# The compression's inner sums in eight pieces, one in each turn of eight groups

### What is the reference?

```python
def compress(kv, pe, w1, w2):
    S = kv.shape[1]
    nc = (S - CMP_LEN) // CMP_STRIDE + 1
    idx = np.arange(nc)[:, None] * CMP_STRIDE + np.arange(CMP_LEN)[None, :]
    blocks = kv[:, idx] + pe[None, None, :, None, :]
    hid = jax.nn.gelu(jnp.einsum('bnlgd,ldf->bngf', blocks, w1))
    return jnp.einsum('bngf,fd->bngd', hid, w2)
```

### Which lines change?

`hidden` is now a step with a number. Each of eight pieces sums 4 of the 32 places for keys and values (8 products) into two banks of its own. The pieces stand within the fifth to the twelfth turn, after the projection of that turn's group, where all 64 products stood ahead of the fifth turn. VectorE copies the first piece to SBUF and adds each later one to it. `cubic`, `product` and `compress` move from the fifth, sixth and seventh turn to the thirteenth, fourteenth and fifteenth. The steps of the index selection are spread over 20 turns where they were spread over 19.

```diff
@@ -214,6 +214,7 @@
     OFF[_name] = _at
     _at += _n
 X0 = META
+PIECES = 8
 CROSSINGS = ((META - 1, META, META), (META + P - 1, META + P, META + P))
 TAIL = range(DC + 5)
 LEVEL_FILL = (2, 2, 2, 2, 1, 1, 2)
@@ -747,13 +748,13 @@
                 steps += [("dots", t, hp) for hp in range(4)] + [None, ("mask", t, 0)]
                 steps += [("round", t, x) for x in range(8)] + [("select", t, 0)]
 
-            before = [[("windows", 0, 0)], [("windows", 0, 1)], [("windows", 1, 0)], [("windows", 1, 1)],
-                      [("hidden", 0, 0)]]
-            within = [[], [], [], [], [("cubic", 0, 0), ("cubic", 1, 0)], [("product", 0, 0), ("product", 1, 0)],
-                      [("compress", 0, 0), ("compress", 1, 0)]]
-            within += [[] for _ in range(len(jobs) - len(within))]
+            before = [[("windows", 0, 0)], [("windows", 0, 1)], [("windows", 1, 0)], [("windows", 1, 1)]]
             n = len(jobs) - len(before)
             before += [[s for s in steps[x * len(steps) // n:(x + 1) * len(steps) // n] if s] for x in range(n)]
+            within = [[] for _ in range(4)] + [[("hidden", x, 0)] for x in range(PIECES)]
+            within += [[("cubic", 0, 0), ("cubic", 1, 0)], [("product", 0, 0), ("product", 1, 0)],
+                       [("compress", 0, 0), ("compress", 1, 0)]]
+            within += [[] for _ in range(len(jobs) - len(within))]
             for was, then_ in zip(before, within):
                 then_ += [("gather", t, hp) for what, t, hp in was if what == "dots"]
             lay.jobs = list(zip(before, jobs, within))
@@ -1240,17 +1241,18 @@
                     turn(g)
 
 
-            def hidden(lay):
-
-                banks = [work.take(pe, lay.name, "hidden", kv) for kv in range(2)]
+            def hidden(lay, piece):
+
+                banks = [work.take(pe, lay.name, "hidden", piece, kv) for kv in range(2)]
                 pe.wait_ge(dve_ready, lay.name, "windows", 1)
                 pe.wait_ge(cmp_w1_in, lay.name, 1)
-                for l in range(32):
+                own = range(32 // PIECES * piece, 32 // PIECES * (piece + 1))
+                for l in own:
                     for kv in range(2):
                         i = mm(banks[kv][:, 0:30], lay.cmp_w1[lay.half[kv], l, :], lay.wins[kv][:, l // 8, l % 8, :],
-                               l == 0, l == 31)
-                        if l == 31:
-                            i.then_inc(*hidden_summed.mark(lay.name, kv))
+                               l == own[0], l == own[-1])
+                        if l == own[-1]:
+                            i.then_inc(*hidden_summed.mark(lay.name, piece, kv))
 
             def compress(lay, kv):
                 w2, hd = w2_sb[2 * lay.i + kv], lay.hid[kv][3]
@@ -1286,7 +1288,7 @@
             second_steps = {}
 
             def second_layer(lay):
-                second_steps.update(hidden=lambda *_: hidden(lay), compress=lambda kv, _: compress(lay, kv),
+                second_steps.update(hidden=lambda x, _: hidden(lay, x), compress=lambda kv, _: compress(lay, kv),
                                     dots=lambda t, x: index_dots(lay, t, x), mean=lambda: branch_mean(lay))
                 for g in lay.lead:
                     turn(g)
@@ -2396,16 +2398,25 @@
                     if g:
                         i.then_inc(*dve_ready.mark(name, "windows", kv))
 
+                def hidden(piece, _):
+                    for kv in range(2):
+                        x, bank = lay.hid[kv][0], work.of(name, "hidden", piece, kv)[:, 0:30]
+                        dve.wait_ge(hidden_summed, name, piece, kv)
+                        if piece == 0:
+                            i = do.tensor_copy(x, bank)
+                        else:
+                            dve.wait_ge(dve_step, name, "hidden", piece - 1, kv)
+                            i = do.tensor_tensor(x, x, bank, ALU.add)
+                        i.then_inc(*dve_step.mark(name, "hidden", piece, kv))
+                        work.empty((name, "hidden", piece, kv), dve_step, name, "hidden", piece, kv)
+
                 def cubic(kv, _):
                     x, cube, e, hd = lay.hid[kv]
 
                     def done(k):
                         return dve_step.mark(name, "cubic", kv, k)
 
-                    dve.wait_ge(hidden_summed, name, kv)
-                    do.tensor_copy(x, work.of(name, "hidden", kv)[:, 0:30]).then_inc(*done(0))
-                    work.empty((name, "hidden", kv), dve_step, name, "cubic", kv, 0)
-                    dve.wait_ge(dve_step, name, "cubic", kv, 0)
+                    dve.wait_ge(dve_step, name, "hidden", PIECES - 1, kv)
                     do.tensor_tensor(cube, x, x, ALU.mult).then_inc(*done(1))
                     dve.wait_ge(dve_step, name, "cubic", kv, 1)
                     do.tensor_scalar(cube, cube, 0.044715, 1.0, ALU.mult, ALU.add).then_inc(*done(2))
@@ -2483,7 +2494,7 @@
                 def cut(b):
                     split_lo(("branch", name, b), [lay.branch[b][:, c, :] for c in range(4)], range(4), (1.0, 0.5, 0.25)[b])
 
-                second_steps.update(windows=windows, cubic=cubic, product=product, compress=compress, gather=gather,
+                second_steps.update(windows=windows, hidden=hidden, cubic=cubic, product=product, compress=compress, gather=gather,
                                     mask=mask, round=round, select=select, scale=scale, cut=cut)
                 for g in lay.lead:
                     turn(g)
```

### Where does the old version spend its time?

How to read it: one execution, slowest core, us unless ns; L and a number is a source line. 1 busy time by engine, 2 the same in 40 slices (tenths; PEclk the granted TensorE clock), 3 DMA queues, 4 the chain that set the end, 5 groups by cost and what they waited for, 6 DMA issues and landing times.

```text
span 1663.7 us, 29719 instructions
## 1 busy us (share of the span) xinstructions
PE 1547.7 (93%) x12063; PEld 1439.1 (86%) x12063; DVE 1164.8 (70%) x2074; ACT 868.7 (52%) x1737; POOL 263.3 (16%) x259
## 2 busy tenths in 40 slices
PE   3999888999999997989888999999899999999986
PEld 2977888888899987779778889999898989999986
DVE  3786785577767877365965589776866679776864
ACT  3576554455546533355754235675454345666453
POOL 1122120022203021011222111122012111112011
PEclk9998999999999999999999899999999999999988
DMA  6521556544355521145329355433548455443541
GB/s 154 140 84 60 132 131 162 114 102 113 116 163 161 159 77 51 51 102 127 102 77 187 89 142 160 143 103 127 184 152 161 128 127 152 128 127 111 201 127 51
DMA packets 258082, 207.10 MB, mean 124 GB/s; under 512 B 76846, under 2 KB 250625, under 8 KB 257818
## 3 DMA queue, kind: packets, MB, share of 16 engines
q1 hardware_dynamic: 248998, 200.80, 43.0%
q10 hardware_dynamic: 8948, 4.40, 1.6%
HBM read 204.14 MB, written 1.05 MB: 123 GB/s over the span
## 4 chain that ended last, share of the span: by engine, by line
PE 60%; DVE 23%; ACT 7%; issue 4%; DMA 3%; SPq 1%; ACTq 1%; POOL 0%; POOLq 0%; DVEq 0%
PE psum L925 57%; DVE weights_lo L1778 9%; ACT weights_hi L1352 3%; DMA weights<-in_b_w_in 2%; PE psum L1070 2%; ACT normed_hi L1455 1%; DVE normed_lo L1936 1%; DVE neg_max L2115 1%; DVE residual L1916 1%; ACT squares L1453 1%; DVE arena L1949 1%; DVE arena L1954 1%; SPq L882 1%; DVE arena L1833 1%; DVE squares L2111 1%
## 5 line engine op out<-in xcount | busy, mean ns | idle before, releaser
L925 PE MATMUL psum<-normed_hi,weights_hi 128*128 128x272 f32 (+1 forms) x2000 | 598.2, 299 | 26.0 <-issue 10.5
L925 PE MATMUL psum<-normed_lo,weights_hi 128*128 128x272 f32 (+1 forms) x2000 | 575.0, 288 | 0.0
L925 PE MATMUL psum<-normed_hi,weights_lo 128*128 128x272 f32 (+1 forms) x2000 | 574.9, 287 | 0.0
L1778 DVE TENSOR_TENSOR weights_lo<-weights,weights_hi 128x1024 fp32r<-128x1024 f32 (+1 forms) x374 | 461.2, 1274 | 75.0 <-ACT weights_hi L1352 74.4
L1352 ACT CAST weights_hi<-weights 128x1024 fp32r<-128x1024 f32 (+1 forms) x374 | 372.7, 1036 | 132.1 <-PE psum L925 63.2
L925 PEld LDWEIGHTS psum<-normed_hi,weights_hi 128*128 128x128 f32 x2000 | 383.1, 192 | 42.8 <-issue 29.0
L925 PEld LDWEIGHTS psum<-normed_lo,weights_hi 128*128 128x128 f32 x2000 | 382.9, 191 | 1.8
L925 PEld LDWEIGHTS psum<-normed_hi,weights_lo 128*128 128x128 f32 x2000 | 383.0, 192 | 0.0
L925 PE MATMUL psum<-arena_rounded,weights_hi 128*128 128x256 f32 (+1 forms) x1536 | 296.6, 294 | 18.6 <-DVE arena_rounded L2094 5.1
L925 PE MATMUL psum<-arena 128*64 128x128 f32 (+16 forms) x2120 | 256.4, 313 | 16.1 <-DVE arena L2342 8.9
L925 PEld LDWEIGHTS psum<-arena_rounded,weights_hi 128*128 128x128 f32 x1536 | 247.2, 195 | 25.3 <-DVE arena_rounded L2094 7.7
(11 more groups left out here) (261 smaller groups left out, 1792.9 us busy)
## 6 DMA issues: line engine op xcount, KB each, us to landing
weights<-in_w_in SPq DMA_DIRECT2D x56, 1024.0 KB, 5.4
weights<-in_b_w_in SPq DMA_DIRECT2D x32, 1024.0 KB, 8.9
weights<-in_c_w_in SPq DMA_DIRECT2D x16, 1024.0 KB, 5.5
weights<-in_a_w_in SPq DMA_DIRECT2D x12, 1024.0 KB, 5.1
weights<-in_w_up SPq DMA_DIRECT2D x12, 1024.0 KB, 5.1
weights<-in_w_in SPq DMA_DIRECT2D x34, 256.0 KB, 4.5
weights<-in_a_w_in SPq DMA_DIRECT2D x32, 256.0 KB, 4.6
weights<-in_a_w_out SPq DMA_DIRECT2D x8, 1024.0 KB, 5.3
```

The lines of the kernel that those rows point to most:

```text
L925: return do.matmul(out, lhsT, rhs, start=start, stop=stop, skip_group_check=True)
L1778: do.tensor_tensor(lo(p)[:, c, :], raw(p)[:, c, :], hi(p)[:, c, :].bitcast(F32), ALU.subtract) \
```

### How fast was the old version?

| what | value |
|---|---|
| time, median of 3 runs | 1659.85 us (1659.56 to 1666.01) |
| the profiled execution's own time | 1665.55 us |
| its span | 1663.7 us |
| PE busy | 1547.7 us (93%), 12063 instructions |
| PEld (weight load) busy | 1439.1 us (86%) |
| DVE busy | 1164.8 us (70%), 2074 instructions |
| ACT busy | 868.7 us (52%) |
| POOL busy | 263.3 us (16%) |
| share of the chain that ended last | PE 60%, DVE 23%, ACT 7%, issue 4%, DMA 3% |
| mean granted clock of TensorE | 0.968 |

### What happened to the run time?

Change in run time: +1.2%.

The changed kernel takes 1680.9 us (median of 4 runs, 1679.59 to 1683.37), the kernel before beside it 1660.8 us. The ratio is 1.0118, with a 95% interval of 1.0098 to 1.0137: slower by 20 us, where 9.5 us less had been forecast. The profiled execution took 1683.37 us with a span of 1681.1 us, against a span of 1663.7 us before.

What follows compares the result with a forecast made beforehand. Where the change acts TensorE was taken to bound the kernel, slowed by a low clock. Terms of 8.8 + 2 - 1.5 were given as a gain of about 9.5 us: 1650.5 us, 8 times in 10 between 1644 and 1657.

Steps and rivals of the forecast that it cites:

- its price for what is added: 14 more VectorE operations per layer, about 0.19 us each, 5 us with the gelu; most fit, 1.5 us charged.
- That the inner sums ran at half clock and that pieces would keep the clock up: Small products in both layers: clock falls to 0.50; pieces of 16 records behind dense projections expected to keep it up.
- 8.8 us: TensorE's path in both layers: time saved in the 128 records and the projections behind them at full clock, 8.8 us.
- 59 ns for a record at full clock: Inner sums: 100 ns per record at half clock, some 59 ns at full, so all 128 take about 7.6 us.
- the sum had 5.4 us: The 128 records at full clock: 4.4 us less in the first layer, 1.0 us less in the second.
- the sum had 3.4 us: Projections behind the small products: 3.0 us and 3.7 us at half clock cost half, saving 3.4 us.
- The 2 us for TensorE's waits on weights that came late: VectorE's 10 us of idling held up weight cuts and DMA; 2 us allowed for TensorE's resulting waits.
- The rival that I named: VectorE sets the pieces' turns, each growing by two additions and a handshake; clock falls in places; 1664 us, no separate chance.

### Why was the prediction wrong?

**The main cause.** Each piece claims two banks of a ring of four PSUM banks that rotations, index dots and the compression share. With two more claims in a turn TensorE comes round to the bank of the last rotation while it is still full. It is full for long because VectorE works in order: it waits for the piece, cuts the next weights for 2.35 us, and only then does the sine multiplication that empties the bank. TensorE stood still for this bank ten times, up to 2.7 us and 15.2 us in all, where the kernel before had 1.1 us. Eight of the ten, 10.3 us, stand at the pieces. The other two, 4.9 us, stand behind the compression's last products, whose own two banks the change moved into a turn with two index dots in place of one. What shows it: with the pieces' banks taken from a second ring of four, that of the projections, and nothing else changed, the kernel took 1665.5 us in place of 1680.9 us; with the additions and waits of seven of the eight pieces left out and the claims kept, 1664.1 us; and claims that hold nothing, put into the kernel before, made it 1674.5 us, where VectorE was already held back by the compression's products. With the compression's two banks moved to the other ring as well it took 1651.3 us, where the kernel before took 1661.0 us. The step of the prediction that failed is its price for what is added: 1.5 us, reckoned from VectorE's work alone, with nothing for the banks.

**That the inner sums ran at half clock and that pieces would keep the clock up: right.** In the kernel before the granted clock was 0.50 of full, 1.2 GHz of 2.4 GHz, with TensorE busy 5.00 us in 5.00 us. It was busy there with products of 64 rows and 30 columns. With the banks of the pieces and of the compression's last products in another ring the clock stayed at 1.00 through the whole stretch of both layers, pieces included. The Trainium skill, TensorE: Matmul & The Clock Gate, "What's actually happening", says that the array runs at 1.2 or at 2.4 GHz by how busy it has been. By that rule pieces between dense projections keep the clock, and the trace agrees (1.00). That the whole sum ran at 0.50 does not follow from it, since TensorE was busy without a gap there; here the measurement decides.

**That the clock would come back in the changed kernel: wrong.** The sum took 8.8 us for it. Reckoned as (1 - clock) times the length of each ten-us stretch, the kernel before lost 6.8 us at low clock in the first layer (0.72 and 0.60) and 3.5 us in the second (0.84 and 0.81), 10.3 us in all. The changed kernel lost 6.8 us in the first (0.90, 0.76, 0.66) and 5.2 us in the second (0.86, 0.79, 0.83), 12.0 us in all. The clock is low around the long pauses (2.44 and 2.71 us) now, as it had been in the small products. Together that is 14.1 us of new pauses and 1.7 us of clock, 15.8 us of the 17.4 us by which the profiled spans differ (20.1 us by the medians). This reckoning counts a low clock within a pause too, so it isn't exact: over the whole run TensorE's idle time grew by 10.1 us and its busy time by 7.3 us.

**The size of the gain: right with the ring out of the way, but in part by luck.** I had forecast 9.5 us (the terms as written, 8.8 + 2 - 1.5, add up to 9.3) and 1650.5 us; with the pieces' and the compression's banks in the other ring it is 9.7 us and 1651.3 us. The banks of the compression moved alone brought 1.7 us with an interval that holds no change, so nearly all of it is the pieces' own. The terms in it were less good: I had 59 ns for a record at full clock and measured 67 ns (8.6 us for 128), so the products themselves gave 3.4 us in the first layer and nothing in the second, where the sum had 5.4 us. The low clock that is gone accounts for 10.3 us by the reckoning above, most of it not in the 128 records but around and behind them, where the sum had 3.4 us. The 2 us for TensorE's waits on weights that came late have nothing to stand for: in the kernel before, no wait of TensorE for a weight cut or a DMA shows between 900 and 1060 us or between 1290 and 1430 us. The errors came near to cancelling.

**The charge of 1.5 us for what is added: this is the step that failed.** I priced the additions by VectorE's busy time, 0.19 us each, and asked whether it had room. It had: they took 0.184 us each, and its busy time in all went from 1164.8 us to 1164.9 us. What wasn't priced is what the pieces hold and what they put in order: two banks of four in each turn, and a wait that pins the weight cut, and the emptying of another bank, behind the piece. In its place the runs showed 15.4 us: by so much the kernel got faster (1680.9 to 1665.5 us) when only the pieces' banks were moved. The code that was shown has both, the two claims per piece and the ring of four.

**The rival that I named** had VectorE setting the turns through additions and a handshake, with the clock falling in places, at 1664 us. Handshake and low clock were there, but additions and handshake cost little by themselves: both were kept in the run with the pieces' and the compression's banks in the projections' ring, which took 1651.3 us. The rival missed the ring as well. The Trainium skill, Perfetto Trace Analysis, "Optimization Strategy", says that the same gap repeated on the engine that should be full can mean that there isn't enough SBUF or PSUM for the next tile. The trace agrees: the same five waits of TensorE for one line of VectorE in each of the two layers, 2.7 us the longest.

### What carries over to other kernels?

When work is cut into pieces and spread over a pipeline, count what each piece claims from shared rings of buffers before you count its busy time: with r claims per turn on a ring of n banks, a bank comes up again after n / r turns, and every consumer must have emptied it by then, through all that stands ahead of it in its own order. The ring's old holders count too: here two of the ten pauses came from banks that were only moved into a turn with one claim more. A piece that must be read by an engine that works in order also holds back all later work of that engine. And look at the granted clock behind each new stall: here the long ones were paid twice, in the pause and in slow stretches behind it.

### What did the runs show of the hardware?

Claims on a buffer ring cost time with no work in them: 16 pairs of empty claims, in two layers, cost 13.4 us. TensorE's granted clock fell in two ways: in a run of 64x30 products that kept it busy without a gap (0.50 over 5 us), and with a pause of 2.71 us behind a piece and one index dot (from 1.00 to 0.79 and then 0.52 over five us each). With pauses of 0.36, 0.82 and 1.26 us ahead of pieces it stayed at 1.00. The same 128 products in runs of 16 records behind dense projections left it at 1.00.
